# A weight ring's slots renumbered, with three loads kept until the first rows land, whole-part transfers and a rearranged row norm

## The diff under test

Part i keeps its place in the order, but the slots are other buffers: slots 0 and 1 are those that come free first (`x_slot`, `late_all`), and the buffers of the former first parts (`raw`) become slots 7 and 8. Six parts (0 to 5) are loaded before the expert stage. Parts 6, 7 and 8 are loaded inside it, after the gathers of expert 0's three blocks have landed and after the small loads of constants and slices, the slice of the final gain among them. A part is one transfer (16 KB a partition), apart from slots 2 and 3, which are filled in halves the first time. The sum of squares takes four matrix products, one for each 32 partitions, in place of one; the roots of three blocks take one ScalarE operation, and the tables are replaced by two VectorE operations behind the root. The last expert's second layer writes the banks of the first layer, and no longer waits for the rows of the expert before it. The last two scalings of the gain come ahead of the squares, and ScalarE loads the table of the sigmoid-weighted unit once ahead of its first use.

```diff
-FIRST_SLOT, X_SLOT = 5, 8
+AHEAD_SLOT, FIRST_SLOT, LAST_EARLY = 2, 4, 6
...
-                load_chunk(sp, a, s.raw[0], s.loaded[0], 0, 0)
                 sp.dma_start(a.out, a.x_perm).then_inc(s.out_in, 16)
...
-                load_part(sp, a, s.x_slot, s.loaded[X_SLOT], X_SLOT)
+                load_part(sp, a, s.x_slot, s.loaded[0], 0)
                 sp.wait_ge(split_low, 3 * NT - 2)
-                load_chunk(sp, a, s.raw[3], s.loaded[1], 0, 3)
-                load_chunk(sp, a, s.late_raw[0], s.loaded[2], 1, 0)
-                load_chunk(sp, a, s.late_raw[1], s.loaded[2], 1, 2)
+                load_part(sp, a, s.late_all, s.loaded[1], 1)
...
-                    for w, (e, chunks) in enumerate(((1, (1, 3)), (0, (4, 5)))):
-                        load_chunk(sp, a, s.ahead[:, w, c * CHUNK:(c + 1) * CHUNK], s.loaded[3 + w], e, chunks[c])
+                    for w in range(2):
+                        load_half(sp, a, s.ahead[:, w, c * CHUNK:(c + 1) * CHUNK], s.loaded[AHEAD_SLOT + w], AHEAD_SLOT + w, c)
                 sp.wait_ge(mixed, NT + 1)
-                for i in range(FIRST_SLOT, X_SLOT):
+                for i in range(FIRST_SLOT, LAST_EARLY):
                     load_part(sp, a, s.last_slots[i - FIRST_SLOT], s.loaded[i], i)
-                sp.wait_ge(added, 2 * NT + 1)
-                load_chunk(sp, a, s.raw[1], s.loaded[0], 0, 2)
-                sp.wait_ge(logits, NT + 1)
-                load_chunk(sp, a, s.raw[2], s.loaded[1], 0, 1)
...
 def load_part(sp, a, slot, loaded, i):
 
+    src = part_rows(a, i)
+    sp.dma_start(slot.rearrange("p (k n) -> p k n", k=src.shape[1]), src).then_inc(loaded, 16)
+
+
+def load_half(sp, a, chunk, loaded, i, half):
+
+    src = part_rows(a, i)
+    k = src.shape[1] // 2
+    sp.dma_start(chunk.rearrange("p (k n) -> p k n", k=k), src[:, half * k:(half + 1) * k, :]).then_inc(loaded, 16)
+
+
+def part_rows(a, i):
+
     n, c = part_order()[0][i]
-    for w, j in enumerate(part_chunks(c)):
-        load_chunk(sp, a, slot[:, w * CHUNK:(w + 1) * CHUNK], loaded, n, j)
+    e = expert(n)
+    return a.w_down[e].rearrange("(p k) n -> p k n", p=P) if c == 2 else a.w_gate_up[e][:, 4 * c:4 * c + 4, :]
...
+            for b in range(FIRST_BLOCKS):
+                sp.wait_ge(s.first_gathered[b], 16)
+            sp.wait_ge(gathered[0], 16)
             sp.dma_start(x.consts[:], a.route_c).then_inc(c_in, 16)
             load_slices(sp, x.gate2_slices, a.vec_rows[3:4, :], c_in)
+            load_slices(sp, s.gain_slices, a.g_final, c_in)
             sp.dma_start(s.quads, a.quads).then_inc(c_in, 16)
-            for i in range(SLOTS, len(order)):
-                sp.wait_ge(used, i - SLOTS + 1)
-                if i - SLOTS + 1 == used_by(0, 2):
-                    load_slices(sp, s.gain_slices, a.g_final, s.first_in)
+            for i in range(LAST_EARLY, len(order)):
+                if i >= SLOTS:
+                    sp.wait_ge(used, i - SLOTS + 1)
                 load_part(sp, a, x.slots[i % SLOTS], loaded[i % SLOTS], i)
...
+            def roots(n):
+
+                act.wait_ge(summed, n + 1)
+                act.activation(x.root[:, n % 2, :], squares_sum(n), ACT.Sqrt, scale=1.0 / D, bias=x.eps[:, 0:1]).then_inc(rooted, 1)
+                act.activation(x.half[:, n % 2, :], squares_sum(n), ACT.Identity, scale=-0.5 / D, bias=x.eps[:, 1:2]).then_inc(rooted, 1)
 
             act.wait_ge(gained, 1)
+            act.activation(x.scrap[:], x.eps[:, 0:1], ACT.Silu)
...
+            mix_gains(LAST - 1)
+            mix_gains(LAST)
             for b in range(BLOCKS):
                 squares(LAST - 1, b)
-            mix_gains(LAST - 1)
-            squares(LAST, 0)
-            roots(LAST - 1, 0)
-            mix_gains(LAST)
-            squares(LAST, 1)
-            squares(LAST, 2)
-            roots(LAST, 0)
+            roots(LAST - 1)
+            for b in range(BLOCKS):
+                squares(LAST, b)
+            roots(LAST)
...
                 c.step(stt(r, w, 1.5, r, ALU.add, ALU.mult))
+                c.step(tt(r, r, s.fin[:, :, e], ALU.mult))
+                c.step(tt(r, r, s.open[:, :, e], ALU.add))
...
-                pe.matmul(squares_sum(n, k), s.quads, x.ss[:, n % 2, b0:b1], start=True, stop=True).then_inc(summed, 1)
+                for g in range(GROUPS):
+                    last = pe.matmul(squares_sum(n)[quad(g), :], s.quads[:, quad(g)], x.ss[:, n % 2, :], start=True, stop=True)
+                last.then_inc(summed, 1)
...
-                if n >= 1:
+                if 1 <= n < LAST:
                     pe.wait_ge(y_ok, BLOCKS * n)
```

More of the change, by code:

```diff
@@ L1937, in load_part, with parts_in @@
 def load_part(sp, a, slot, loaded, i):
+    src = part_rows(a, i)
[5 more added lines that the diff above has]
+def part_rows(a, i):
     n, c = part_order()[0][i]
-    for w, j in enumerate(part_chunks(c)):
-        load_chunk(sp, a, slot[:, w * CHUNK:(w + 1) * CHUNK], loaded, n, j)
+    e = expert(n)
+    return a.w_down[e].rearrange("(p k) n -> p k n", p=P) if c == 2 else a.w_gate_up[e][:, 4 * c:4 * c + 4, :]
+def parts_in(i):
+    return 16 * (i // SLOTS + (2 if i % SLOTS in (AHEAD_SLOT, AHEAD_SLOT + 1) else 1))
 def list_rows(dve, c, digits, rowf, wrap, x):
@@ L1963, in __init__ @@
         self.raw = s.raw + s.late_raw
-        self.slots = [s.raw_all[:, 0:2 * CHUNK], s.raw_all[:, 2 * CHUNK:4 * CHUNK], s.late_all]
+        self.slots = [s.x_slot, s.late_all]
         self.slots += [s.ahead[:, w, :] for w in range(2)]
-        self.slots += s.last_slots + [s.x_slot]
+        self.slots += s.last_slots + [s.raw_all[:, 0:2 * CHUNK], s.raw_all[:, 2 * CHUNK:4 * CHUNK]]
         self.silu, self.h = s.silu5, s.h5
@@ L2099, in __init__ @@
         self.over_ready, self.over_listed = t.sem("over_ready"), t.sem("over_listed")
-def load_chunk(sp, a, raw, loaded, n, j):
-    load_expert_chunk(sp, a, raw, loaded, expert(n), j)
 def load_expert_chunk(sp, a, raw, loaded, e, j):
@@ L2127, in part_order @@
     return order, {part: i for i, part in enumerate(order)}
-def part_chunks(c):
-    return (4, 5) if c == 2 else (c, c + 2)
 def products(pe, dst, high, low, w_high, w_low, start, stop):
@@ L2161, in main_experts @@
     LAST = NE - 1
-    ROWS_IN = 48 + 16 * (2 + GROUPS)
-    SLICES_IN, GAINS_IN = 144 + 128, 144 + 128 + 16 * GROUPS
+    ROWS_IN = 48 + 16 * (2 + 2 * GROUPS)
+    SLICES_IN = 144 + 128
     CODED, PLACED, LISTED_OK = 4, 4, 3
@@ L2167, in main_experts @@
     gate_up = first_sums.rearrange("p b (w e) -> p b w e", w=2)
-    sums = x.p_layers[:, BLOCKS:2 * BLOCKS, 0:SLICE]
     silu, h = (v[:, 0:BLOCKS * ES].rearrange("p (b e) -> p b e", b=BLOCKS) for v in (x.silu, x.h))
@@ L2174, in used_by, with sums_of, squares_sum @@
         return place[n, c] + 1
-    def rounds(n):
-        return [(0, BLOCKS)]
     def row_of(n, b):
         return s.xg[n % TURNS_OF_X][:, b, 0:SLICE]
-    def squares_sum(n, k):
-        return x.p_layers[:, k, 0:BLOCKS] if n == LAST else x.p_ss[:, n % 2, :]
+    def sums_of(n):
+        return x.p_layers[:, 0:BLOCKS, 0:SLICE] if n == LAST else x.p_layers[:, BLOCKS:2 * BLOCKS, 0:SLICE]
+    def squares_sum(n):
+        return x.p_list[:, 0:BLOCKS] if n == LAST else x.p_ss[:, n % 2, :]
     def gains_of(n):
@@ L2291, in mix_gains @@
                     act.activation(gains[:, b, :], s.gain_slices, ACT.Identity, scale=s.fin[:, b, e:e + 1], bias=s.open[:, b, e:e + 1]).then_inc(gained, 1)
[L2293 to L2307, removed]
+            def roots(n):
+                act.wait_ge(summed, n + 1)
+                act.activation(x.root[:, n % 2, :], squares_sum(n), ACT.Sqrt, scale=1.0 / D, bias=x.eps[:, 0:1]).then_inc(rooted, 1)
+                act.activation(x.half[:, n % 2, :], squares_sum(n), ACT.Identity, scale=-0.5 / D, bias=x.eps[:, 1:2]).then_inc(rooted, 1)
             act.wait_ge(gained, 1)
+            act.activation(x.scrap[:], x.eps[:, 0:1], ACT.Silu)
             for n in range(NE):
                 if n == 2:
-                    act.wait_ge(s.first_in, GAINS_IN)
+                    act.wait_ge(c_in, ROWS_IN)
                 if n >= 2:
-                    whole(n - 2)
+                    for b in range(BLOCKS):
+                        squares(n - 2, b)
+                    mix_gains(n - 2)
+                    roots(n - 2)
                 act.wait_ge(used, used_by(n, 1))
@@ L2387, in add_y, with end_rows @@
                     dve.wait_ge(z_in[n % NG], 16 * BLOCKS * (n // NG))
-                c.step(stt(s.ty[:, b, :], sums[:, b, :], s.gate[:, b, e:e + 1], x.gate2_slices[:], ALU.mult, ALU.mult))
+                c.step(stt(s.ty[:, b, :], sums_of(n)[:, b, :], s.gate[:, b, e:e + 1], x.gate2_slices[:], ALU.mult, ALU.mult))
                 tt(row_of(n, b), row_of(n, b), s.ty[:, b, :], ALU.add).then_inc(y_ok, 1)
[L2391 to L2395, removed]
+            def end_rows(n):
+                e = expert(n)
+                r, w, half, root = (v[:, n % 2, :] for v in (x.rstd, x.tmp, x.half, x.root))
```

(41 more changed lines are left out.)

## The computation

```python
# 1024 tokens of 1024 channels; attention and Fourier mixing come first, then:
h2 = modulate(rmsnorm(x, g_norm2[i]), sh2, sc2)
moe = hierarchical_moe(h2.reshape(b * n, d), ...)     # 32 experts, each token in the best 2 of one group of 8
x = x + gt2 * moe
return rmsnorm(x, g_final)

# one expert on its rows:
ys = (jax.nn.silu(xb @ w_gate[e]) * (xb @ w_up[e])) @ w_down[e]     # 1024 -> 2 x 512 -> 1024, float32
```

## Where the time went without the edit

| | before |
|---|---|
| time, median of 3 (range) | 1202.94 us (1202.22 to 1203.23) |
| the profiled execution, its time and span | 1203.64 us, 1201.7 us |
| PE busy over the span | 1136.0 us (95%) |
| DVE, ACT, POOL busy | 700.8, 489.3, 361.5 us |
| DMA over the span | 339.65 MB, mean 283 GB/s |
| DMA in the slices of 30 us from 690 to 1140 us | 397 to 409 GB/s, engines 90% busy or more |

### Its profile

One profiled execution on the slowest core, in us unless ns is written; L12 is line 12 of the kernel. 1 busy time (PEld: TensorE's weight loads), 2 busy tenths in 40 slices (PEclk: granted clock), 3 DMA queues, 4 the chain that ended last, 5 costly groups with the idle time before them and its releaser, 6 DMA issues.

```text
span 1201.7 us, 32579 instructions
## 1 busy us (share of the span) xinstructions
PE 1136.0 (95%) x13840; PEld 829.9 (69%) x13840; DVE 700.8 (58%) x1470; ACT 489.3 (41%) x1068; POOL 361.5 (30%) x418
## 2 busy tenths in 40 slices
PE   4799999999999999999995999999999999999995
PEld 1799988888878887888874655555556555565563
DVE  1765553334187888864466566667566566554644
ACT  3842111121265666642220054445444444533444
POOL 0000000000220000010004436666676666665532
PEclk8899999999999999999997999999999999999998
DMA  9739854444377777455279899999999999999981
GB/s 375 280 129 318 295 191 145 145 149 145 105 243 241 156 173 173 117 169 221 113 255 366 313 397 408 406 409 407 404 409 406 405 408 404 406 405 408 402 360 46
DMA packets 99893, 339.65 MB, mean 283 GB/s; under 512 B 20751, under 2 KB 54311, under 8 KB 72035
## 3 DMA queue, kind: packets, MB, share of 16 engines
q1 hardware_dynamic: 74803, 302.02, 67.2%
q0 software_dynamic: 13248, 21.08, 4.9%
q10 hardware_dynamic: 11696, 14.46, 4.4%
HBM read 315.41 MB, written 35.16 MB: 292 GB/s over the span
## 4 chain that ended last, share of the span: by engine, by line
PE 43%; DMA 11%; DVE 1%; issue 1%; SPq 0%; ACT 0%; POOL 0%; ACTq 0%; POOLq 0%; DVEq 0%
PE p_layers L2489 23%; PE p_layers L2517 11%; DMA x<-in_w_gate_up 3%; DMA arena<-in_w_gate_up 3%; DMA raw<-in_w_down 3%; PE p_y L2137 3%; PE p_y L2138 2%; PE p_y L2139 2%; DMA raw<-in_w_gate_up 2%; PE p_hl L2475 1%; PE p_turn L1826 1%; PE p_turn L1836 1%; SPq L2114 0%; DMA arena<-in_g_final 0%; DVE x L2402 0%
## 5 line engine op out<-in xcount | busy, mean ns | idle before, releaser
L1926 POOL DMA_INDIRECT x<-x_rows,arena x96 | 99.8, 1040 | 96.9 <-DMA out<-x,arena 64.5
L2232 POOL DMA_INDIRECT out<-x,arena x96 | 98.1, 1022 | 100.8 <-DVE x L2402 71.2
L2489 PE MATMUL p_layers<-slot,xt 128*32 128x256 f32 x1920 | 107.6, 380 | 1.2 <-DMA slot<-in_w_gate_up 1.1
L2281 ACT ACTIVATE arena<-x 128x256 f32<-128x256 f32 x96 | 40.0, 417 | 157.5 <-DVE x L2389 144.6
L2137 PE MATMUL p_a<-tokens_high,half_high 128*128 128x512 f32 (+1 forms) x272 | 101.7, 374 | 0.2 <-DVE half_low L715 0.2
L2138 PE MATMUL p_a<-tokens_low,half_high 128*128 128x512 f32 (+1 forms) x272 | 100.9, 371 | 0.0
L2139 PE MATMUL p_a<-tokens_high,half_low 128*128 128x512 f32 (+1 forms) x272 | 100.8, 370 | 0.0
L2216 POOL DMA_INDIRECT x<-out,arena x84 | 90.6, 1078 | 25.6 <-issue 25.6
L2489 PEld LDWEIGHTS p_layers<-slot,xt 128*32 128x32 f32 x1920 | 63.2, 110 | 39.3 <-issue 2.0
L516 POOL MEMSET folds<- 128x2 f32 x1 | 0.1, 102 | 271.5 <-ACT home L680 271.5
L1165 DVE CUSTOM_DVE_ANT_0 prob<-p_s,low_home 128x597 f32<-128x597 f32 (+5 forms) x92 | 65.6, 751 | 20.6 <-PE p_s L1246 14.6
(11 more groups left out here) (412 smaller groups left out, 2655.3 us busy)
## 6 DMA issues: line engine op xcount, KB each, us to landing
slot<-in_w_gate_up SPq DMA_DIRECT2D x40, 1024.0 KB
raw<-in_w_ada SPq DMA_DIRECT2D x24, 1024.0 KB, 7.9
raw<-in_w_gate_up SPq DMA_DIRECT2D x24, 1024.0 KB
arena<-in_w_gate_up SPq DMA_DIRECT2D x22, 1024.0 KB
ahead<-in_w_gate_up SPq DMA_DIRECT2D x22, 1024.0 KB
ahead<-in_w_down SPq DMA_DIRECT2D x22, 1024.0 KB
slot<-in_w_down SPq DMA_DIRECT2D x22, 1024.0 KB
x<-in_w_gate_up SPq DMA_DIRECT2D x20, 1024.0 KB
```

What stands on the lines that cost most here:

```text
L1926: pool.indirect_dma_start(s.xg[n % TURNS_OF_X][:, b, :], None, a.x_rows.rearrange("n g r -> (n g) r"), bass.IndirectOffsetOnAxis(ap=s.toke ...
L2232: pool.indirect_dma_start(out_slices, bass.IndirectOffsetOnAxis(ap=s.token[:, b, e:e + 1], axis=0), row_of(n, b), None, bounds_check=GROUP ...
L2489: last = pe.matmul(first_sums[quad(g), b, :], x.xt[n % 2][:, k, b, :], weights[:, r, 2 * g * ES:2 * (g + 1) * ES], start=(k == 0), stop=(k ...
```

## A guess before measuring

The prediction took the expert stage to be bound by its weight stream more than by TensorE. Gap +5, chunk +2.6, rate -2.5 and tail -2.5 summed to +2.6 us, giving 1205.5 us, range 1197 to 1212.

## On the chip

The kernel now needs 2.2% more time.

| | before | after |
|---|---|---|
| time, median | 1203.09 us | 1229.81 us (1228.22 to 1230.98) |
| ratio to before, 95% interval | | 1.0221 [1.0203, 1.0239] |
| span of the profiled execution | 1201.7 us | 1228.8 us |
| busy PE, DVE, ACT, POOL | 1136.0, 700.8, 489.3, 361.5 us | 1136.4, 699.7, 452.7, 356.4 us |
| DMA from 740 to 1100 us | 406 GB/s | 393 GB/s |

The change made the kernel 2.2% slower, some 26.7 us; TensorE is busy for as long as before and idle for longer.

The account below looks back on a forecast made before the run.

Parts of the forecast that it names:

- a longer gap in the weight stream: Start of expert stage: kept loads begin near 656 us, leaving a 14 us gap, some 2 filled, against 6.8: +5 us.
- one chunk more in its full part: Weight stream: the sixth kept chunk, formerly loaded in an unfilled stretch, now costs 2.6 us of a full one: +2.6 us.
- the shorter tail: Behind the last weights: the last layer's VectorE wait falls away, fewer ScalarE operations, scalings earlier, two VectorE operations added: -2.5 us.
- The kernel is bound by its weight stream: Expert stage: bound by weights more than TensorE, which lives off the ring until about 1013 us; stream some 406 GB/s.
- One transfer for a part may raise the rate by a per cent or nothing, -2.5: Weight stream: one transfer for a part, with runs twice as long, may raise the rate slightly: -2.5 us.
- The other side that the prediction named: Expert stage: longer runs save 1.5% of 450 us, first rows land by 650, gap 10 us: about 1197 us; faster 0.28.

## Looking back

### Why the prediction was wrong

The prediction said 1205.5 us, in a range of 1197 to 1212, slower being the likeliest; it took 1229.8 us. The side was right by luck: the terms that pointed to it (a longer gap in the weight stream, one chunk more in its full part), less the shorter tail, came to 1 to 1.6 us of the 26.7 when the long runs were taken out.

**The main cause, which the prediction did not have: the longer run of a weight transfer delays the row gathers and scatters, which share the DMA engines, and the loop of rows becomes slower than TensorE and the weights.** With one transfer of 16 KB a partition the kernel took 1229.8 us; with the same transfer cut into runs of 8 KB a partition it took 1205.3 us, the rest of the change in place (ratios to before 1.0221 and 1.0008). The long transfers alone, put into the kernel before, made it 2.8% slower (1236.7 us).

The queues of the two kernels from 740 to 1100 us (packets, MB, share of 16 engines; q1 carries weights, q0 rows). Before:

```profile
q1 hardware_dynamic: 17943, 130.67, 89.5%
q0 software_dynamic: 9712, 14.54, 11.3%
```

After:

```profile
q1 hardware_dynamic: 8813, 128.32, 86.8%
q0 software_dynamic: 8385, 12.25, 9.7%
```

A weight packet takes 0.895 x 16 x 360 / 17943 = 287 ns before and 567 ns after. The counts are those of one packet for each run and 16 more for each transfer: before, 124.6 transfers of 1024 KB give 124.6 x (128 + 16) = 17942, after, 61.2 of 2048 KB give 61.2 x (128 + 16) = 8813. So a run is one packet, and it is twice as long. The time that an expert's last scatter needs from issue to landing grows from 7.4 to 10.1 us (medians).

While such a scatter is on its way, the two queues move about as many packets: from 809 to 820 us of the trace after, 285 packets of weights and 283 of rows, and with a sixth row buffer 9236 and 9119 over the whole 360 us. Before, it is 17943 and 9712, so the row queue was short of turns for part of the time at most. The Trainium skill, on the page "DMA: Bandwidth & Descriptors", section "Queues, rings and completion order", says that a DMA engine takes turns between its queues by whole packets; the equal counts agree with it. So fewer and longer weight packets also mean fewer turns for the rows. An estimate: the rows of one expert are 26 packets an engine (8385 in 20 turns of the loop on 16 engines), and a row packet takes 67 ns; with one weight packet beside each they need 26 x (567 + 67) ns = 16.5 us after, against 26 x (287 + 67) ns = 9.2 us before. No run separates this limit from the landing time of a single scatter.

What the delay does is read from GpSimd's timeline (start, length, instruction, idle before and its cause). Before:

```profile
805.80 1.00 POOL L1926 DMA_INDIRECT x<-x_rows,arena  x1 [1.74 <-DMA out<-x,arena]
...
812.33 0.97 POOL L2232 DMA_INDIRECT out<-x,arena  x1 [0.30 <-issue]
...
819.58 1.00 POOL L1926 DMA_INDIRECT x<-x_rows,arena  x1 [1.99 <-DMA out<-x,arena]
```

After:

```profile
743.03 1.00 POOL L1919 DMA_INDIRECT x<-x_rows,arena  x1 [4.31 <-DMA out<-x,arena]
...
802.95 0.99 POOL L1919 DMA_INDIRECT x<-x_rows,arena  x1 [4.03 <-DMA out<-x,arena]
...
809.47 0.97 POOL L2235 DMA_INDIRECT out<-x,arena  x1 [0.30 <-issue]
...
821.02 1.00 POOL L1919 DMA_INDIRECT x<-x_rows,arena  x1 [6.60 <-DMA out<-x,arena]
```

There are five row buffers, so the gather of expert n + 2 waits until the scatter of expert n - 3, issued just one turn earlier, has landed. The loop is then three gathers, three scatters and a landing: 13.8 us before (805.80 to 819.58) and 18.1 us after (802.95 to 821.02), plus some extra GpSimd work in every third turn (743.03 to 802.95 is three turns: 20.0 us each; the mean turn from 740 to 1100 us is 18.5 us). What TensorE needs for an expert when it does not wait is read from the same products of two experts in a row. Before, 16.0 us:

```profile
741.57 5.39 PE L2489 MATMUL p_layers<-slot,xt 128*32 128x256 f32 x96
...
757.56 5.39 PE L2489 MATMUL p_layers<-raw,xt 128*32 128x256 f32 x96
```

After, 15.6 us; the 0.4 us less lies at the small matrix products for the sum of squares, now four in place of one, which the prediction left out:

```profile
833.83 5.37 PE L2507 MATMUL p_layers<-slot,ht 128*32 128x256 f32 x96
...
849.43 5.37 PE L2507 MATMUL p_layers<-raw,ht 128*32 128x256 f32 x96
```

Before, the loop fitted beside TensorE with little to spare; after, it is the slowest of all, and TensorE waits for rows, with the ring full and the DMA engines idle at times. The waits from 700 to 1150 us and, for TensorE, 700 to 1180 us (total, times, longest, us). Before, where TensorE waited for weights alone, 8.6 us in all:

```profile
POOL x L1926 <- DMA out<-x,arena: 64.5, 27, 7.3
```

```profile
DVE arena L2339 <- DMA x<-x_rows,arena: 14.8, 9, 4.3
```

```profile
PE p_layers L2517 <- DMA raw<-in_w_down: 2.3, 2, 1.2
```

After:

```profile
POOL x L1919 <- DMA out<-x,arena: 123.3, 23, 8.9
```

```profile
DVE arena L2335 <- DMA x<-x_rows,arena: 170.5, 24, 14.2
```

```profile
PE p_layers L2479 <- issue: 42.5, 13, 8.5
```

The trace names no releaser for TensorE's waits (`issue`); the chain that ended last shows what they come behind: the gathered rows land, VectorE scales and transposes them, TensorE begins.

```profile
1081.42 7.60 DMA x<-x_rows,arena
1089.05 1.29 DVE arena L2335 x3
...
1092.96 2.90 issue
1095.86 6.75 PE p_layers L2479 x94
```

After eight of these waits the next products run slower, too:

```profile
821.23 7.54 PE L2479 MATMUL p_layers<-ahead,xt 128*32 128x256 f32 x96 [5.66 <-issue]
```

They took 7.54 us in place of 5.39: TensorE had stood idle for 5.66 us, and the granted clock was 0.50 (1.2 GHz) from 821 to 825 us and 1.00 (2.4 GHz) again from 829. The eight together took 14.3 us more than eight times 5.39. That is about what the shorter work of the experts saves (0.4 us each), so TensorE's busy time is the same in both kernels. With a sixth row buffer, which takes the scatter out of the loop, the kernel with long transfers took no longer than the one before (1204.7 us, ratio 0.9998), though the gathers still land late and TensorE still waits 21.6 us from 700 to 1180 us.

**The steps of the prediction.**

- "The kernel is bound by its weight stream": right of the kernel before and of the changed kernel with short runs, where TensorE's waits are for weights. After the change it no longer held (TensorE waited 42.5 us for rows), and the whole sum was built on it.
- "One transfer for a part may raise the rate by a per cent or nothing, -2.5": the step that failed. The rate did rise, from 406 to some 415 GB/s where the stream was full, which is 2% and more than the term allowed. But the term saw the transfers only from the side of the weights, and put at nothing what longer packets cost the gathers and scatters at the same engines; with runs of 8 KB put back that cost, 24.5 us of the time, was gone. The other side that the prediction named, a gain by longer runs, was the opposite of what they did.
- The gap of the stream, +5 us by later loads: right. The third gather landed by 651.3 us (forecast 652), the kept loads were issued from 657.0 (656), and the idle time was 12.4 us against 6.8 (7.7 with the stretch from 680 to 700 us, which the prediction left out).
- One chunk of 1024 KB moved into the full part of the stream, +2.6 us, and with the gap a total of +7.6 us at the end of the stream: too high. With short runs the last products of the first layer began 3.8 us (two transfers) and 5.1 us (one transfer) later than before, at 1174.98 and 1176.31 against 1171.18 us.
- The tail behind the last weights, -2.5 us: right in kind, a little small. From those products to the end it is 30.5 us before and 26.8 us in both kernels with short runs.
- So without the long runs the change moves the time, by the ratios, by +1.0 us (one transfer a part; 1.0008, interval 0.9992 to 1.0023) or +1.6 us (two transfers; 1.0013, 1.0004 to 1.0023), where these terms had come to +5.1.

**What stays open.** With 16 KB runs in two transfers of even and odd partitions the kernel took 1219.9 us, not 1229.8. TensorE's waits for rows were 37.9 us there, against 42.5 (700 to 1180 us), so they are about half of the difference; the rest, and the cause, were not tried. How much of the 14.3 us of slower products would have been spent waiting for rows anyway was not separated either.

### What to carry to other kernels

Before a big stream is given longer runs, look for small transfers that share its DMA engines and lie in a loop (a gather that waits for a scatter that has just been issued): here their landing time grew with the length of one run of the stream, and 2% more rate cost 2% of the kernel. Compare the length of that loop with the pace of the busiest engine before the change; here 16.0 us of TensorE stood against a loop of 13.8 us, longer in every third turn, and no share of busy time showed it. Count the packets of both queues, too: where they come out equal, the small transfers get no more turns. One more buffer in the loop brought the same time here as short runs (1204.7 and 1205.3 us).

### What the runs showed of the hardware that was not expected

- A run of 16 KB went as one packet: 567 ns in the mean, against 287 ns with runs of 8 KB, and the same 2048 KB transfer cut into 8 KB runs gave 304 ns. The stream gains little by it (406 to some 415 GB/s).
- Each transfer of weights brought 16 packets more than it has runs: 124.6 x (128 + 16) = 17942 where 17943 were counted, and 62.5 x (256 + 16) = 17000 where 17006 were, with one transfer of 8 KB runs.
- With long runs the queue of the rows moved about one packet for each of the weight queue: 283 to 285 in 11 us, and with a sixth row buffer 9119 to 9236 in 360 us.
- A part loaded as two transfers of 64 neighbouring partitions brought the stream from 406 down to 227 GB/s, at a full DMA share, while even and odd partitions kept it at 412 GB/s from 740 to 900 us. The Trainium skill's page "DMA: Bandwidth & Descriptors", section "The descriptor swizzle", puts partitions 0 to 63 and 64 to 127 on different ports; the rate agrees with that, but no run here showed the ports themselves.
